# Interleaved expert slots: token rows loaded and stored by halves, and loaded from SP's queue

## The chip, the cores and the metric

The program runs on one core of one Trainium2 chip. A core has TensorE (PE: matmuls and transposes), VectorE (DVE), ScalarE (ACT), GpSimd (POOL) and SyncE (SP), which here only issues DMAs. Each engine has its own instruction stream, and semaphores tie them together; ScalarE and GpSimd issue DMAs too. All DMAs run on the same 16 DMA engines. SBUF, the working memory, has 128 partitions; HBM lies outside. The metric is device time in microseconds, from the slowest core, of which there is one.

## The reference

One step of a two-layer decoder trunk on 512 prompt tokens and 32 sample tokens (8 sequences of 4), with a model width of 1024, all in float32. Layer 0 mixes tokens with a convolution module, layer 1 with stick-breaking attention; after each stands a mixture of experts in two levels. Only that part is touched:

```python
def hier_moe(x, w_coarse, b_coarse, w_fine, b_fine, w_gate, w_up, w_down):
    coarse = (xt @ w_coarse) + b_coarse                 # 4 groups
    g_top, g_idx = lax.top_k(softmax(coarse), 1)
    fine = take_along_axis(einsum('nd,gde->nge', xt, w_fine) + b_fine, g_idx)
    e_top, e_idx = lax.top_k(softmax(fine), 2)          # 2 of the group's 8 experts
    ...
    h = silu(einsum('nd,edf->nef', xt, w_gate)) * einsum('nd,edf->nef', xt, w_up)
    y = einsum('nef,efd->nd', h * comb[:, :, None], w_down)
```

So each of the 544 tokens goes to 2 of 32 experts. An expert has three matrices of 1 MB: gate and up (1024 x 256) and down (256 x 1024).

## The kernel before

`stage_moe` runs once per layer. Tokens lie in five blocks (four of 128, one of 32). It has two phases, then a gather.

**Routing.** For each block TensorE finishes the mixer's output projection (`features`) and computes the router's logits, and VectorE chooses the experts (`choose`). TensorE then counts, with a triangular matrix, how many earlier tokens go to the same expert, and VectorE turns that rank into a row number (`place`, lines 926 to 932). GpSimd scatters the block's normalised rows with two indirect DMAs, one for each of a token's experts, to the HBM tensor `slots_in`: expert e, rank r at row 64 e + r. An expert has 64 such slots (`CAP`); a token of rank 64 or more goes to a far region of 512 rows for that expert.

**The experts, in 16 pairs.** Two experts together have 128 slots, which lie side by side in HBM. ScalarE issues the load of these 128 rows to one of two buffers (`rows_in`, line 836), always for two pairs ahead, after the gate of the running pair. TensorE transposes the rows (`turn_pair`, line 656), computes gate and up (line 651, each expert on its 64 columns), and down (line 668). VectorE and ScalarE copy the result out of PSUM into a buffer `yo`, and GpSimd stores it with one DMA to `slots_out` (line 710). SP streams the weights: a ring of four experts, that is of two pairs. `weights(g + 2)` is issued once gate and up of pair g are done, `weights_down(g + 2)` once its down projection is. Weights of pairs 0 and 1 are loaded ahead, those of pair 1 when `features` is done.

**The gather.** After all pairs GpSimd gathers each token's two result rows (line 1101), and VectorE adds them, weighted, to X. Between the phases each engine reads a flag and skips a loop for experts with more than 64 tokens; that loop isn't run with these inputs.

What sets the order is the instruction stream of each engine, written out by hand, and the semaphores. DMAs that one engine issues go to its own queue: SP's (q1 in the profile), ScalarE's (q10), GpSimd's (q0).

Of the kernel before, what the change touches and what calls it, by code (L numbers as in the profile page):

```python
# [12 lines left out]
F32 = mybir.dt.float32  # L13
# [28 lines left out]
CAP = 64  # L42
MAIN = NE * CAP
FAR = SEQ
assert TOK - CAP <= FAR
NROWS = MAIN + NE * FAR
RING = 4
# [39 lines left out]
class Kernel:  # L87


    def __init__(self, nc, ctx, dram):  # L90
        self.nc, self.ctx, self.d = nc, ctx, dram
        self.sems = []
        self.settled = nc.alloc_semaphore(name="waits_carried")
        self.X = self.sb("X", [P, NB, D])
        self.arena = self.sb("arena", [P, A_END])
        self.ident = self.sb("ident", [P, P])
        self.before = self.sb("before", [P, P])
        self.ones = self.sb("ones", [P, P])
# [11 lines left out]
        self.xs_dram = nc.dram_tensor("slots_in", [NROWS, D], F32, kind="Internal").ap()  # L110
        self.ys_dram = nc.dram_tensor("slots_out", [NROWS, D], F32, kind="Internal").ap()
        self.near = self.sb("near", [P, NB, 2], I32)
# [212 lines left out]
def stage_conv(K):  # L325
# [33 lines left out]
    with nc.Block() as block:  # L359
        @block.sync  # L360
        def _(sp):
# [4 lines left out]
            sp.dma_start(K.w2, d["conv_w_pw2"][0].rearrange("(k p) c -> p k c", p=P)).then_inc(K.s_w2, 16)  # L366
            sp.dma_start(K.xs_dram[0:MAIN].rearrange("(n p) c -> p n c", p=P), K.zero_rows.unsqueeze(1).to_broadcast([P, MAIN // P, D])).then_inc(K.s_zero, 16)
            sp.wait_ge(s["tail"], 4)
# [225 lines left out]
def stage_moe(K, layer, src, w, s_w, finish=None):  # L594
# [8 lines left out]
    K.s_wdown = [K.sem(f"{L}wdown{v}") for v in range(RING // 2)]  # L603
    s_rows = [K.sem(f"{L}rows{i}") for i in range(2)]
    s_store = [K.sem(f"{L}store{v}") for v in range(2)]
# [18 lines left out]
    ci, fi = (tmp(NB, 8).bitcast(U32) for _ in range(2))  # L624
    gi, pen, ef, jump = tmp(NB, 1), tmp(NB, NG), tmp(NB, 2), tmp(NB, 2)
    lm, m12, mine = tmp(NB, NE), tmp(NB, 2, NE), tmp(NB, 2, NE)
    rank, slot = tmp(NB, 2), tmp(NB, 2)
    before, ones = (tmp(P // 2).bitcast(BF16) for _ in range(2))
# [47 lines left out]
    with nc.Block() as block:  # L676
        @block.sync
        def _(sp):
# [4 lines left out]
            def weights_down(g):  # L683
                for q in range(2):
                    load_down(K, sp, layer, 2 * g + q, 2 * (g % 2) + q, K.s_wdown[g % 2])

            weights(0)
            weights_down(0)
            sp.wait_ge(s["y"], 2 * NB)
            weights(1)  # L690
            weights_down(1)
            for g in range(PAIRS - 2):
                sp.wait_ge(s["up"], g + 1)
                weights(g + 2)
                sp.wait_ge(s["out"], g + 1)
                weights_down(g + 2)

        @block.gpsimd
        def _(pool):
# [7 lines left out]
            for g in range(PAIRS):  # L707
                pool.wait_ge(s["ya"], g + 1)
                pool.wait_ge(s["yv"], g + 1)
                pool.dma_start(K.ys_dram[P * g:P * g + P, :], yo[g % 2]).then_inc(s_store[g % 2], 16)  # L710
            for v in range(2):
                pool.wait_ge(s_store[v], 8 * PAIRS)

        @block.tensor
        def _(pe):
# [68 lines left out]
            def turn_pair(g):  # L784
                pe.wait_ge(s_rows[g % 2], 16 * (g // 2 + 1))
                if g >= 2:
                    pe.wait_ge(s["ya"], g - 1)
                    pe.wait_ge(s["yv"], g - 1)
                v = g % 2
                turn_rows(xr[g % 2], K.ps[4 + 2 * v:6 + 2 * v]).then_inc(s["turned"], 1)  # L790

# [20 lines left out]
        def _(act):  # L812
# [20 lines left out]
            nc.scalar.activation(ex, ex, ACT.Exp).then_inc(s["exp"], 1)  # L833

            def rows_in(g):
                act.dma_start(xr[g % 2], K.xs_dram[P * g:P * g + P, :]).then_inc(s_rows[g % 2], 16)

            act.wait_ge(s["scattered"], 16 * 2 * NB)
            rows_in(0)
            rows_in(1)  # L840
            for g in range(PAIRS):
                v = g % 2
                act.wait_ge(s["gate"], g + 1)
                if g + 2 < PAIRS:
                    act.wait_ge(s["turned"], g + 1)
                    rows_in(g + 2)
                if g:
# [3 lines left out]
                if g >= 2:  # L851
                    act.wait_ge(s_store[v], 16 * (g // 2))
                nc.scalar.activation(yo[v][:, 0:512], K.ps[4 + 2 * v][:], ACT.Copy).then_inc(s["ya"], 1)  # L853

        @block.vector
        def _(dve):
# [6 lines left out]
            v.memset(ef, 0.0)  # L863
            v.memset(slot, 0.0)
            v.memset(cm, 0.0)
# [35 lines left out]
            def choose(b):  # L901
# [65 lines left out]
            for g in range(PAIRS):  # L967
# [13 lines left out]
                if g >= 2:  # L981
                    dve.wait_ge(s_store[p], 16 * (g // 2))
# [4 lines left out]
    turns = FAR // P  # L987
    Y = K.region(A_HN, NB, 2, D)
    with nc.Block() as block:
        @block.sync  # L990
        def _(sp):
            flag = reg(sp, K.over[0:1, 0:1], 1)
            with sp.If(flag > 0):
                sp.wait_ge(r["ready"], 1)
                with sp.Fori(0, NE) as e:
# [3 lines left out]
                    for c in range(turns):  # L999
                        n = turns * e + c  # L1000
                        sp.wait_ge(r["turned"], n + 1)
                        K.settle(sp)
                        sp.dma_start(xr[0], K.xs_dram[bass.ds(P * n + MAIN, P), :]).then_inc(r["in"], 16)

# [64 lines left out]
        def _(pool):  # L1069
            flag = reg(pool, K.over[0:1, 0:1], 1)  # L1070
            with pool.If(flag > 0):
                pool.sem_inc(r["stored"], 1)
                nc.gpsimd.memset(xr[1], 0.0).then_inc(r["zero"], 1)
                pool.wait_ge(r["zero"], 1)
                for i in range(turns * 2):
                    pool.dma_start(K.xs_dram[MAIN:].rearrange("(i n p) c -> i p n c", i=turns * 2, p=P)[i], xr[1].unsqueeze(1).to_broadcast([P, NE // 2, D])).then_inc(r["far"], 16)
                pool.wait_ge(r["far"], 16 * 2 * turns)
# [3 lines left out]
                pool.wait_ge(r["far"], 16 * 2 * turns + 32 * NB)  # L1081
                pool.sem_inc(r["ready"], 1)
                with pool.Fori(0, NE * turns) as n:
                    pool.wait_ge(r["ya"], n + 2)
                    pool.wait_ge(r["yv"], n + 2)
                    K.settle(pool)
                    pool.dma_start(K.ys_dram[bass.ds(P * n + MAIN, P), :], yo[0]).then_inc(r["store"], 16)
                    pool.wait_ge(r["store"], 16 * n + 16)
                    pool.sem_inc(r["stored"], 1)
                for b, rr in enumerate(ROWS):  # L1090
# [5 lines left out]
    with nc.Block() as block:  # L1096
        @block.gpsimd
        def _(pool):
            for b, rr in enumerate(ROWS):
                for j in range(2):  # L1100
                    pool.indirect_dma_start(Y[0:rr, b, j, :], None, K.ys_dram[0:MAIN], bass.IndirectOffsetOnAxis(ap=K.near[0:rr, b, j:j + 1], axis=0)).then_inc(s_g[b], 16)

# [693 lines left out]
```

## Time and profile before

| | |
|---|---|
| median of 3 runs | 1657.57 us (1650.23 to 1659.09) |
| the profiled execution | 1650.23 us, span 1648.0 us |
| mean granted TensorE clock | 0.881 |
| busy in the span | PE 75%, DVE 31%, ACT 20%, POOL 10% |
| moved | 337.50 MB, mean 205 GB/s |
| expert weights | 192 loads of 1 MB |

The profile is of one execution. Its span runs from the first to the last instruction. The page cuts it into 40 slices of 41.2 us and gives for each how busy the engines were and how many GB/s the DMA engines moved. Other views are tables: who waited for whom, busy time by windows, DMA traffic by queue, and instructions in order of time. The expert phase of layer 0 lies at about 370 to 652 us, that of layer 1 at about 1322 to 1604 us.

### The profile page before, as it was taken

The page shows a single profiled execution, that of the slowest core. Times are in us where ns is not written, and L with a number is a line of the kernel's source. Part 1 is how long each engine was busy: PE and PEld are TensorE (multiplying, and loading weights), DVE is VectorE, ACT ScalarE, POOL GpSimd, SP SyncE. Part 2 cuts the span into 40 slices and gives each one's busy share as a digit, 9 for nine tenths or more (in the row PEclk, how much of TensorE's full clock was granted, in tenths as well). Part 3 has the DMA queues.
Part 4 walks back from the last instruction along what each step waited for, and adds up shares of the span by engine and source line. Part 5 has one row for each costly group of instructions (what it writes and reads, how often), then busy time and mean ns, then how long its engine had stood idle before and what let it go on. Part 6 is the DMA issues. An engine that isn't in the chain of part 4 may idle for free. (4 is left out here: it accounts for less than half of the span.)

```text
span 1648.0 us, 16738 instructions
## 1 busy us (share of the span) xinstructions
PE 1240.4 (75%) x6380; PEld 773.0 (47%) x6380; DVE 505.2 (31%) x1052; ACT 332.0 (20%) x572; POOL 172.8 (10%) x189
## 2 busy tenths in 40 slices
PE   1899858949778776289997589988889587777770
PEld 0676634526344443168886354544445254344430
DVE  1188864332111111400002332237732411111114
ACT  1323423210000000200001233328731100000001
POOL 0445630010000000200000200000000100000002
PEclk9999979979888888589999798988999788888895
DMA  6111804067999996332234444512040669999975
GB/s 154 47 52 52 331 6 154 26 261 269 398 401 400 399 398 261 109 91 75 76 97 178 153 153 162 195 51 103 1 154 26 234 251 399 398 401 400 399 298 182
DMA packets 233963, 337.50 MB, mean 205 GB/s; under 512 B 17858, under 2 KB 189890, under 8 KB 233880
## 3 DMA queue, kind: packets, MB, share of 16 engines
q1 hardware_dynamic: 208712, 284.87, 48.0%
q0 software_dynamic: 9600, 34.61, 5.4%
q10 hardware_dynamic: 15584, 17.11, 2.9%
q8 instruction: 44, 0.72, 0.2%
q14 instruction: 23, 0.19, 0.0%
HBM read 295.55 MB, written 41.87 MB: 205 GB/s over the span
## 5 line engine op out<-in xcount | busy, mean ns | idle before, releaser
L651 PE MATMUL psum<-arena 128*64 128x256 f32 x2048 | 282.9, 445 | 100.9 <-DMA arena<-moe_w_up 97.8
L651 PEld LDWEIGHTS psum<-arena 128*64 128x64 f32 x2048 | 173.8, 162 | 221.9 <-DMA arena<-moe_w_up 120.7
L1180 PE MATMUL psum<-arena 128*128 128x272 f32 x768 | 179.0, 397 | 6.0 <-DMA arena<-sb_w_qkv 6.0
L1180 PEld LDWEIGHTS psum<-arena 128*128 128x128 f32 x768 | 147.7, 192 | 37.2 <-issue 6.3
L723 PE MATMUL psum<-arena 128*128 128x512 f32 (+1 forms) x320 | 142.4, 600 | 9.0 <-ACT arena L580 7.9
L668 PE MATMUL psum<-arena 128*64 128x512 f32 x512 | 116.9, 597 | 19.5 <-DVE arena L977 19.5
L407 PE MATMUL psum<-arena 128*128 128x272 f32 x512 | 121.8, 398 | 9.1 <-ACT arena L470 8.1
L973 DVE TENSOR_TENSOR arena<-arena,psum 128x256 f32<-128x256 f32 x32 | 13.5, 421 | 361.7 <-PE psum L651 361.7
L407 PEld LDWEIGHTS psum<-arena 128*128 128x128 f32 x512 | 98.1, 193 | 34.5 <-issue 14.8
L526 DVE SCALAR_TENSOR_TENSOR psum<-arena,vec,psum 128x512 f32<-128x512 f32 x138 | 92.9, 748 | 8.5 <-PE psum L417 8.4
L723 PEld LDWEIGHTS psum<-arena 128*128 128x128 f32 (+1 forms) x320 | 55.2, 177 | 84.5 <-issue 83.9
L710 POOL DMA_DIRECT2D slots_out<-arena x32 | 17.2, 538 | 569.5 <-DVE arena L983 569.5
L668 PEld LDWEIGHTS psum<-arena 128*64 128x64 f32 x512 | 40.5, 136 | 75.3 <-issue 75.3
L394 POOL TENSOR_TENSOR arena<-arena 128x512 f32<-128x512 f32 x56 | 71.2, 1272 | 7.3 <-POOL arena L394 0.5
L853 ACT ACTIVATE arena<-psum 128x512 f32<-128x512 f32 x32 | 19.1, 597 | 260.3 <-PE psum L668 260.3
L1404 PE MATMUL psum<-arena 128*64 128x512 f32 x128 | 63.4, 653 | 1.4 <-DVE arena L1433 1.4
L462 ACT ACTIVATE arena<-arena,vec 128x512 f32<-128x512 f32 x64 | 44.1, 718 | 99.8 <-POOL arena L394 84.8
L1203 DVE TENSOR_SCALAR arena<-psum 128x272 f32 x24 | 10.6, 442 | 174.5 <-PE psum L1180 174.5
L849 ACT ACTIVATE arena<-psum 128x256 f32<-128x256 f32 x32 | 12.3, 383 | 249.7 <-PE psum L651 249.7
L656 PE MATMUL psum<-ident,arena 128*128 128x128 f32 x256 | 36.7, 289 | 30.0 <-DMA arena<-slots_in 30.0
L1392 PE MATMUL psum<-ident,arena 128*128 128x128 f32 x256 | 38.6, 314 | 23.0 <-ACT arena L1447 21.6
L1686 DVE TENSOR_TENSOR_SCAN arena<-arena 128x384 f32<-128x384 f32 (+2 forms) x64 | 49.8, 810 | 4.8 <-ACT arena L1647 4.7
(231 smaller groups left out, 1270.9 us busy)
## 6 DMA issues: line engine op xcount, KB each, us to landing
arena<-moe_w_gate SPq DMA_DIRECT2D x64, 1024.0 KB, 13.0
arena<-moe_w_up SPq DMA_DIRECT2D x64, 1024.0 KB, 12.3
arena<-moe_w_down SPq DMA_DIRECT2D x64, 1024.0 KB, 11.7
arena<-slots_in ACTq DMA_DIRECT2D x32, 512.0 KB, 5.8
slots_out<-arena POOLq DMA_DIRECT2D x32, 512.0 KB, 6.8
arena<-cache_k SPq DMA_DIRECT2D x32, 512.0 KB, 5.5
arena<-cache_v SPq DMA_DIRECT2D x32, 512.0 KB, 5.2
arena<-sb_w_qkv SPq DMA_DIRECT2D x24, 512.0 KB, 3.5
```

The costliest lines, as they stand in the source:

```text
L394: nc.gpsimd.tensor_tensor(C3[ct % 2], prods[(NPOOL * ct) % 3] if i == 1 else C3[ct % 2], prods[(NPOOL * ct + i) % 3], ALU.add).then_inc(s[ ...
L407: last = nc.tensor.matmul(banks[n][:, 0:HALF], wt[ct % 2][:, k, h, :], HT[:, k, halves[n]], start=(k == 0), stop=(k == KT - 1))
L462: nc.scalar.activation(prods[n % 3], U[:, ct, j:j + SEQ], ACT.Copy, scale=K.vec[:, ct, V_DW + j:V_DW + j + 1]).then_inc(s["ready"], 1)
L526: ins = nc.vector.scalar_tensor_tensor(out=out, in0=x, scalar=wj, in1=y, op0=ALU.mult, op1=ALU.add)
L651: last = mat(K.ps[m][half[q], 0:FE], xe[:, k, q, :], (wg, wu)[m][u][:, k, :], start=(k == 0), stop=(k == KT - 1))
L656: last = nc.tensor.transpose(banks[k // 4][:, k % 4 * P:(k % 4 + 1) * P], rows[:, k * P:(k + 1) * P], K.ident[:])
L668: last = mat(K.ps[4 + 2 * v + n][half[q], :], hT[:, j * P + q * CAP:j * P + (q + 1) * CAP], wd[u][:, j, n * 512:(n + 1) * 512], start=(j = ...
L723: last = mat(K.ps[g % 4][0:r, :], src[:, k, b * P:b * P + r], w[:, k, n * 512:(n + 1) * 512], start=(k == 0), stop=(k == KT - 1))
L1180: last = nc.tensor.matmul(K.ps[2 * u + n][:, 0:HALF], wt[u][:, k, :], HT[:, k, n * HALF:(n + 1) * HALF], start=(k == 0), stop=(k == KT - 1))
L1392: last = nc.tensor.transpose(K.ps[TB[m % 3]][:, g * P:(g + 1) * P], kp[v][:, g, m * P:(m + 1) * P], K.ident[:])
L1404: mm(z[:, 0:PAST], qb[v][:, m * R:(m + 1) * R], KS[:, m, :], start=(m == 0), stop=(m == KT - 1))
L1686: last = nc.vector.tensor_tensor_scan(out[:, ::-1], src[:, ::-1], first_open[:, SEQ - n:SEQ][:, ::-1], 0.0, ALU.mult, ALU.max)
```

## The change

Expert e, rank r now lies at row 32 r + e of `slots_in` and `slots_out`, each expert having 640 rows (`EROWS`). The far region and the jump to it are gone. The slots of one expert are thus 32 rows (128 KB) apart, and a view `xs_rows[e, 0:64]` names them. The loads and the stores of a pair become two DMAs of 64 rows each, to or from 64 partitions. The loads move from ScalarE to SP, use three buffers, and are issued for three pairs ahead. `place` computes the row in one instruction.

```diff
-MAIN = NE * CAP
-FAR = SEQ
-NROWS = MAIN + NE * FAR
+EROWS = P * -(-TOK // P)
...
+    xs_rows = K.xs_dram.rearrange("(r e) c -> e r c", e=NE)
+    ys_rows = K.ys_dram.rearrange("(r e) c -> e r c", e=NE)
...
+            def rows_in(g):
+                for q in range(2):
+                    sp.dma_start(xr[g % 3][half[q], :], xs_rows[2 * g + q, 0:CAP, :]).then_inc(s_rows[g % 3], 16)
+
             weights(0)
             weights_down(0)
             sp.wait_ge(s["y"], 2 * NB)
             weights(1)
             weights_down(1)
+            sp.wait_ge(s["scattered"], 16 * 2 * NB)
+            for g in range(3):
+                rows_in(g)
             for g in range(PAIRS - 2):
                 sp.wait_ge(s["up"], g + 1)
                 weights(g + 2)
+                if g + 3 < PAIRS:
+                    rows_in(g + 3)
                 sp.wait_ge(s["out"], g + 1)
                 weights_down(g + 2)
...
-                pool.dma_start(K.ys_dram[P * g:P * g + P, :], yo[g % 2]).then_inc(s_store[g % 2], 16)
+                for q in range(2):
+                    pool.dma_start(ys_rows[2 * g + q, 0:CAP, :], yo[g % 2][half[q], :]).then_inc(s_store[g % 2], 16)
...
-                pe.wait_ge(s_rows[g % 2], 16 * (g // 2 + 1))
+                pe.wait_ge(s_rows[g % 3], 32 * (g // 3 + 1))
...
-            def rows_in(g):
-                act.dma_start(xr[g % 2], K.xs_dram[P * g:P * g + P, :]).then_inc(s_rows[g % 2], 16)
-
-            act.wait_ge(s["scattered"], 16 * 2 * NB)
-            rows_in(0)
-            rows_in(1)
             for g in range(PAIRS):
                 v = g % 2
                 act.wait_ge(s["gate"], g + 1)
-                if g + 2 < PAIRS:
-                    act.wait_ge(s["turned"], g + 1)
-                    rows_in(g + 2)
...
-                v.tensor_scalar(jump[x, b, :], ef[x, b, :], float(FAR - CAP), float(MAIN - CAP), ALU.mult, ALU.add)
...
                 do(v.tensor_reduce(rank[x, b, :].unsqueeze(2), mine[x, b], AX.X, ALU.add))
-                v.scalar_tensor_tensor(out=slot[x, b, :], in0=ef[x, b, :], scalar=float(CAP), in1=rank[x, b, :], op0=ALU.mult, op1=ALU.add)
-                do(v.scalar_tensor_tensor(out=jump[x, b, :], in0=rank[x, b, :], scalar=float(CAP), in1=jump[x, b, :], op0=ALU.is_ge, op1=ALU.mult))
-                do(v.tensor_tensor(slot[x, b, :], slot[x, b, :], jump[x, b, :], ALU.add))
-                v.tensor_copy(K.pos[x, b, :], slot[x, b, :]).then_inc(s["pos"], 1)
+                v.scalar_tensor_tensor(out=K.pos[x, b, :], in0=rank[x, b, :], scalar=float(NE), in1=ef[x, b, :], op0=ALU.mult, op1=ALU.add).then_inc(s["pos"], 1)
...
-            v.tensor_scalar(K.near[:], slot, MAIN - 1.0, None, ALU.min)
+            do(v.scalar_tensor_tensor(out=rank, in0=rank, scalar=float(NE), in1=ef, op0=ALU.mult, op1=ALU.add))
+            v.tensor_scalar(K.near[:], rank, NE * CAP - 1.0, None, ALU.min)
```

The skipped loop for overfull experts is rewritten for the same layout; it has five turns an expert instead of four.

How the streams stand, first SP's at the start of layer 0's expert phase: before, the weights of pair 1 are followed by those of pair 2.

```order
L586 DMA arena<-moe_w_gate 128x8x256
L586 DMA arena<-moe_w_up 128x8x256
L591 DMA arena<-moe_w_down 128x2x1024 x2
L586 DMA arena<-moe_w_gate 128x8x256
L586 DMA arena<-moe_w_up 128x8x256
L586 DMA arena<-moe_w_gate 128x8x256
L586 DMA arena<-moe_w_up 128x8x256
L591 DMA arena<-moe_w_down 128x2x1024 x2
```

The same place of SP's stream after the change.

```order
L583 DMA arena<-moe_w_gate 128x8x256
L583 DMA arena<-moe_w_up 128x8x256
L588 DMA arena<-moe_w_down 128x2x1024 x2
L688 DMA arena<-slots_in 64x1024 x6
L583 DMA arena<-moe_w_gate 128x8x256
L583 DMA arena<-moe_w_up 128x8x256
L583 DMA arena<-moe_w_gate 128x8x256
L583 DMA arena<-moe_w_up 128x8x256
L688 DMA arena<-slots_in 64x1024 x2
L588 DMA arena<-moe_w_down 128x2x1024 x2
```

Six half loads (pairs 0 to 2) stand between the weights of pair 1 and of pair 2, and then two in each pair, between gate and up weights and down weights.

GpSimd's stream in layer 1's expert phase before: the casts of two constants, ten scatters, one store a pair.

```order
L700 CAST arena<-before 128x128
L701 CAST arena<-ones 128x128
L706 DMA slots_in<-arena,pos 18432x1024 x10
L710 DMA slots_out<-arena 128x1024 x16
L676 UNCONDITIONAL_BRANCH
```

After the change.

```order
L708 CAST arena<-before 128x128
L709 CAST arena<-ones 128x128
L714 DMA slots_in<-arena,pos 20480x1024 x10
L719 DMA slots_out<-arena 64x1024 x32
L675 UNCONDITIONAL_BRANCH
```

The sixteen stores of 128 rows have become 32 of 64.

VectorE in layer 0, `place` of blocks 3 and 4 and the start of what follows, before.

```order
L926 TENSOR_TENSOR arena<-arena,psum 128x64
L928 TENSOR_REDUCE arena<-arena 128x2
L929 SCALAR_TENSOR_TENSOR arena<-arena 128x2
L930 SCALAR_TENSOR_TENSOR arena<-arena 128x2
L931 TENSOR_TENSOR arena<-arena 128x2
L932 CAST pos<-arena 128x2
L926 TENSOR_TENSOR arena<-arena,psum 32x64
L928 TENSOR_REDUCE arena<-arena 32x2
L929 SCALAR_TENSOR_TENSOR arena<-arena 32x2
L930 SCALAR_TENSOR_TENSOR arena<-arena 32x2
L931 TENSOR_TENSOR arena<-arena 32x2
L932 CAST pos<-arena 32x2
```

After the change.

```order
L924 TENSOR_TENSOR arena<-arena,psum 128x64
L926 TENSOR_REDUCE arena<-arena 128x2
L927 SCALAR_TENSOR_TENSOR pos<-arena 128x2
L924 TENSOR_TENSOR arena<-arena,psum 32x64
L926 TENSOR_REDUCE arena<-arena 32x2
L927 SCALAR_TENSOR_TENSOR pos<-arena 32x2
L941 SCALAR_TENSOR_TENSOR arena<-arena 128x10
L942 TENSOR_SCALAR near<-arena 128x10
```

Three instructions a block are gone behind the reduction, and one is added ahead of `near`.

## Rows read from the trace of the kernel before

**Rows 1.** The page: GB/s moved, in 40 equal slices of the span.

```profile
GB/s 154 47 52 52 331 6 154 26 261 269 398 401 400 399 398 261 109 91 75 76 97 178 153 153 162 195 51 103 1 154 26 234 251 399 398 401 400 399 298 182
```

**Rows 2.** Waits of PE: who for whom, us in total, times, longest.

```profile
PE psum L651 <- DMA arena<-moe_w_up: 97.8, 26, 5.5
...
PE psum L656 <- DMA arena<-slots_in: 30.0, 2, 15.0
```

**Rows 3.** Windows: PE, PEld, DVE, ACT, POOL busy us (x), PEclk, DMA share, GB/s.

```profile
408.00:426.00 18.00, 11.92 (x74) 6.43 (x74) 2.73 (x5) 0.98 (x2) 0.53 (x1) 0.81 1.06 400
...
498.00:516.00 18.00, 14.14 (x96) 7.89 (x94) 2.73 (x5) 0.98 (x2) 0.53 (x1) 0.90 1.06 399
```

**Rows 4.** DMA queues, 400 to 636 us: packets, MB, share of 16 engines.

```profile
q1 hardware_dynamic: 60606, 80.92, 92.4%
q0 software_dynamic: 1872, 6.82, 7.1%
q10 hardware_dynamic: 1728, 6.29, 6.5%
```

**Rows 5.** Timeline of POOL, 385 to 662 us: start, us, instruction, idle before it.

```profile
415.00 0.53 POOL L710 DMA_DIRECT2D slots_out<-arena  x1 [11.81 <-DVE arena L983]
...
638.95 0.53 POOL L710 DMA_DIRECT2D slots_out<-arena  x1 [19.32 <-DVE arena L983]
653.04 0.53 POOL L710 DMA_DIRECT2D slots_out<-arena  x1 [13.56 <-DVE arena L983]
661.07 1.01 POOL L1101 DMA_INDIRECT arena<-slots_out,near  x1 [7.49 <-PEq L1096]
```

**Rows 6.** DMA queues, 893.9 to 898.4 us (4.5 us), stores of k_rows and v_rows.

```profile
q1 hardware_dynamic: 462, 1.89, 102.0%
```

**Rows 7.** DMA queues, 898.4 to 900.5 us (2.1 us), the stores' end.

```profile
q1 hardware_dynamic: 199, 0.68, 101.0%
```

**Rows 8.** DMA queues, 5 to 10.5 us (5.5 us), the load of x_prompt.

```profile
q1 hardware_dynamic: 490, 1.97, 99.6%
```

**Rows 9.** Timeline of SP, 0 to 30 us: the issues behind x_prompt's.

```profile
3.67 0.49 SPq L212 DMA_DIRECT2D X<-x_sample  x1
4.20 0.43 SPq L213 DMA_DIRECT2D arena<-state_conv  x1
4.67 19.86 SPq L185 DMA_DIRECT2D arena<-conv_w_pw  x4
```

**Rows 10.** DMA queues, 10.8 to 15.4 us (4.6 us), mostly state_conv.

```profile
q1 hardware_dynamic: 310, 0.96, 103.7%
```

**Rows 11.** DMA queues, 1316 to 1318.5 us (2.5 us), last scatters of layer 1.

```profile
q1 hardware_dynamic: 135, 0.51, 49.5%
q0 software_dynamic: 161, 0.50, 49.0%
```

**Rows 12.** Timelines of POOL, ACT and PE, 355 to 371 us.

```profile
355.57 0.96 POOL L706 DMA_INDIRECT slots_in<-arena,pos  x1 [3.52 <-DVE pos L932]
356.83 0.96 POOL L706 DMA_INDIRECT slots_in<-arena,pos  x1 [0.30 <-issue]
...
359.27 0.86 POOL L706 DMA_INDIRECT slots_in<-arena,pos  x1 [0.30 <-issue]
367.11 0.82 ACTq L836 DMA_DIRECT2D arena<-slots_in  x2
370.38 0.88 PE L656 MATMUL psum<-ident,arena 128*128 128x128 f32 x3 [15.00 <-DMA arena<-slots_in]
```

**Rows 13.** Timeline of DVE, 353 to 355 us: `place` of block 3.

```profile
353.91 0.22 DVE L928 TENSOR_REDUCE arena<-arena 128x2 f32<-128x64 f32 x1
354.16 0.16 DVE L929 SCALAR_TENSOR_TENSOR arena<-arena 128x2 f32<-128x2 f32 x1
354.24 0.15 DVE L930 SCALAR_TENSOR_TENSOR arena<-arena 128x2 f32<-128x2 f32 x1
354.43 0.16 DVE L931 TENSOR_TENSOR arena<-arena 128x2 f32<-128x2 f32 x1
354.62 0.17 DVE L932 CAST pos<-arena 128x2 int32<-128x2 f32 x1
```

More of the change, by code:

```diff
@@ L109, in __init__ @@
         self.ps = [self.psum[:, 512 * i:512 * i + 512] for i in range(8)]
-        self.xs_dram = nc.dram_tensor("slots_in", [NROWS, D], F32, kind="Internal").ap()
-        self.ys_dram = nc.dram_tensor("slots_out", [NROWS, D], F32, kind="Internal").ap()
+        self.xs_dram = nc.dram_tensor("slots_in", [NE * EROWS, D], F32, kind="Internal").ap()
+        self.ys_dram = nc.dram_tensor("slots_out", [NE * EROWS, D], F32, kind="Internal").ap()
         self.near = self.sb("near", [P, NB, 2], I32)
@@ L603, in stage_moe @@
     K.s_wdown = [K.sem(f"{L}wdown{v}") for v in range(RING // 2)]
-    s_rows = [K.sem(f"{L}rows{i}") for i in range(2)]
+    s_rows = [K.sem(f"{L}rows{i}") for i in range(3)]
     s_store = [K.sem(f"{L}store{v}") for v in range(2)]
@@ L624, in stage_moe @@
     ci, fi = (tmp(NB, 8).bitcast(U32) for _ in range(2))
-    gi, pen, ef, jump = tmp(NB, 1), tmp(NB, NG), tmp(NB, 2), tmp(NB, 2)
+    gi, pen, ef = tmp(NB, 1), tmp(NB, NG), tmp(NB, 2)
     lm, m12, mine = tmp(NB, NE), tmp(NB, 2, NE), tmp(NB, 2, NE)
-    rank, slot = tmp(NB, 2), tmp(NB, 2)
+    rank = tmp(NB, 2)
     before, ones = (tmp(P // 2).bitcast(BF16) for _ in range(2))
@@ L709, in _ @@
                 pool.wait_ge(s["yv"], g + 1)
[L710 removed]
+                for q in range(2):
+                    pool.dma_start(ys_rows[2 * g + q, 0:CAP, :], yo[g % 2][half[q], :]).then_inc(s_store[g % 2], 16)
             for v in range(2):
[L712 removed]
+                pool.wait_ge(s_store[v], 16 * PAIRS)
         @block.tensor
@@ L789, in turn_pair @@
                 v = g % 2
-                turn_rows(xr[g % 2], K.ps[4 + 2 * v:6 + 2 * v]).then_inc(s["turned"], 1)
+                turn_rows(xr[g % 3], K.ps[4 + 2 * v:6 + 2 * v]).then_inc(s["turned"], 1)
             pe.wait_ge(s["exp"], 2)
@@ L851, in _ @@
                 if g >= 2:
-                    act.wait_ge(s_store[v], 16 * (g // 2))
+                    act.wait_ge(s_store[v], 32 * (g // 2))
                 nc.scalar.activation(yo[v][:, 0:512], K.ps[4 + 2 * v][:], ACT.Copy).then_inc(s["ya"], 1)
@@ L863, in _ @@
             v.memset(ef, 0.0)
-            v.memset(slot, 0.0)
+            v.memset(rank, 0.0)
             v.memset(cm, 0.0)
@@ L981, in _ @@
                 if g >= 2:
-                    dve.wait_ge(s_store[p], 16 * (g // 2))
+                    dve.wait_ge(s_store[p], 32 * (g // 2))
                 v.tensor_copy(yo[p][:, 512:D], K.ps[5 + 2 * p][:]).then_inc(s["yv"], 1)
@@ L986, in stage_moe @@
     r = {n: K.sem(f"{L}all_{n}") for n in names}
-    turns = FAR // P
+    turns = EROWS // P
     Y = K.region(A_HN, NB, 2, D)
@@ L999, in _ @@
                     for c in range(turns):
-                        n = turns * e + c
-                        sp.wait_ge(r["turned"], n + 1)
+                        sp.wait_ge(r["turned"], turns * e + c + 1)
                         K.settle(sp)
-                        sp.dma_start(xr[0], K.xs_dram[bass.ds(P * n + MAIN, P), :]).then_inc(r["in"], 16)
+                        sp.dma_start(xr[0], xs_rows[bass.ds(e, 1), P * c:P * c + P, :].rearrange("e r c -> (e r) c")).then_inc(r["in"], 16)
         @block.tensor
@@ L1074, in _ @@
                 pool.wait_ge(r["zero"], 1)
-                for i in range(turns * 2):
-                    pool.dma_start(K.xs_dram[MAIN:].rearrange("(i n p) c -> i p n c", i=turns * 2, p=P)[i], xr[1].unsqueeze(1).to_broadcast([P, NE // 2, D])).then_inc(r["far"], 16)
-                pool.wait_ge(r["far"], 16 * 2 * turns)
+                fills = NE * CAP // P
+                for i in range(1, turns * 2):
+                    pool.dma_start(K.xs_dram.rearrange("(i n p) c -> i p n c", i=turns * 2, p=P)[i], xr[1].unsqueeze(1).to_broadcast([P, fills, D])).then_inc(r["far"], 16)
+                pool.wait_ge(r["far"], 16 * (2 * turns - 1))
                 for b, rr in enumerate(ROWS):
@@ L1080, in _ @@
                         pool.indirect_dma_start(K.xs_dram, bass.IndirectOffsetOnAxis(ap=K.pos[0:rr, b, j:j + 1], axis=0), HN[0:rr, b, :], None).then_inc(r["far"], 16)
-                pool.wait_ge(r["far"], 16 * 2 * turns + 32 * NB)
+                pool.wait_ge(r["far"], 16 * (2 * turns - 1) + 32 * NB)
                 pool.sem_inc(r["ready"], 1)
[L1083 to L1089, printed above, removed]
+                with pool.Fori(0, NE) as e:
+                    for c in range(turns):
+                        pool.wait_ge(r["ya"], turns * e + c + 2)
+                        pool.wait_ge(r["yv"], turns * e + c + 2)
+                        K.settle(pool)
+                        pool.dma_start(ys_rows[bass.ds(e, 1), P * c:P * c + P, :].rearrange("e r c -> (e r) c"), yo[0]).then_inc(r["store"], 16)
+                        pool.wait_ge(r["store"], 16 * (turns * e + c) + 16)
+                        pool.sem_inc(r["stored"], 1)
                 for b, rr in enumerate(ROWS):
@@ L1100, in _ @@
                 for j in range(2):
-                    pool.indirect_dma_start(Y[0:rr, b, j, :], None, K.ys_dram[0:MAIN], bass.IndirectOffsetOnAxis(ap=K.near[0:rr, b, j:j + 1], axis=0)).then_inc(s_g[b], 16)
+                    pool.indirect_dma_start(Y[0:rr, b, j, :], None, K.ys_dram[0:NE * CAP], bass.IndirectOffsetOnAxis(ap=K.near[0:rr, b, j:j + 1], axis=0)).then_inc(s_g[b], 16)
         @block.scalar
```

3 lines of the change are left out of this document (1 added, 2 removed).

## The prediction

> **What bounds the kernel now.** I read the slices of the page first. In two stretches, one for each expert layer, the core moves 398 to 401 GB/s in slice after slice [rows 1]. The reader is to see a ceiling there, not a busy engine. The waits of TensorE say the same: 97.8 us in 26 waits for expert weights, and only 30.0 us in 2 waits for the token rows, 15 us at the start of each layer [rows 2]. The table by windows shows that inside the stretch the 16 DMA engines are busy all the time (share 1.06), while TensorE has 12 to 14 us of work in 18 [rows 3]. Over 236 us the traffic is three queues: weights at 92.4%, results going out (q0) at 7.1%, token rows coming in (q10) at 6.5% [rows 4]. So the second line of the change, by which rows are loaded three pairs ahead from another queue, can win nothing inside the loop: no pair but the first waits for rows. What counts there is what each byte costs a DMA engine. From pair 2 to pair 14 a pair takes (638.95 - 415.00) / 12 = 18.66 us [rows 5], for 6.29 MB of weights and 1.05 MB of rows.
>
> I express the price of a transfer as engine time per MB: share x window x 16 / MB. Row loads through q10 cost 6.5% x 236 x 16 / 6.29 = 39 us per MB, the results in q0 7.1% x 236 x 16 / 6.82 = 39 [rows 4]. Spread over 16 engines, a pair's 0.524 MB of rows in takes 1.28 us, and so does 0.524 MB out.
>
> **The change part by part.**
>
> *Rows in, by halves.* A load of 128 rows to 128 partitions becomes two loads of 64 rows to 64 partitions, one expert each, because an expert's rows now lie 32 rows apart. Bytes and row size stay. No row of this trace is a 64-partition transfer, so I look at its neighbours below 128. The last load ahead of the conv weights is state_conv, 240 rows into 120 partitions [rows 9]; while it runs, the DMA engines are busy 103.7% and move 0.96 MB in 4.6 us, 79.5 us per MB [rows 10]. The 128-partition load of x_prompt just ahead of it moved 1.97 MB in 5.5 us at the same full business, 44.5 per MB [rows 8]. On the way out, 128-partition rows of K and V cost 102.0% x 4.5 x 16 / 1.89 = 38.9 per MB [rows 6]; the stretch that ends with the 32 rows of v_rows_s costs 33.9 engine-us for 0.68 MB [rows 7], and with 0.55 MB of it at 38.9 the 0.13 MB in 32 partitions are left with 12.5, or 95 per MB. So transfers that leave partitions out take about twice as long a packet, with every engine busy all the while. The exception is one that is mixed with others: while the last 32-row scatters go out between weights that come in, q0 costs 49.0% x 2.5 x 16 / 0.50 = 39 per MB, the same as its neighbour q1 [rows 11].
>
> From this: half loads follow each other in SP's own queue, with nothing between, so they are like state_conv. The extra is 79.5 - 44.5 = 35 us per MB, 35 x 0.524 / 16 = 1.15 us a pair. Rows 0 to 2 are loaded ahead of the saturated stretch, rows 3 to 15 in it: 13 pairs x 1.15 x 2 layers = **+29.8 us**. Nothing hides it, since the stretch is bound by these engines. The bounds: 0, if 64 partitions are served as 128 are; and 95 - 39 = 56 per MB, 1.83 us a pair, +47.7 us.
>
> The Trainium skill has a reason for it ("SBUF — State Buffer", Door 1: The DMA port swizzle): DMA bandwidth depends on how many of 16 ports the partitions reach, and partitions 0 to 63 reach only the even eight, 64 to 127 the odd eight. By its port figure a half moves at 218 GB/s, 1.2 us more a pair in and as much out. By that rule, the trace agrees on size (state_conv at 210 GB/s), but the mixed scatter pays nothing.
>
> *Results out, by halves.* The same split on GpSimd's queue. These leave one after the other while SP's queue is never empty, in the other direction, as the mixed scatter did [rows 11]: I take 0. If they pay like rows 7 or 10, 14 pairs x 2 x 1.15 = +32.2 us; that is a rival. GpSimd issues one more DMA a pair, 0.53 us of an engine that has some 17 us free [rows 5]. After the last pair it is on the path: issue at 653.04, the gather starts at 661.07. The second issue comes 0.53 later at least, 1.26 at most (the pitch of two scatters, 356.83 less 355.57, [rows 12]); with 0.53 and the 0.30 between them seen there I take 0.83, **+1.7 us** for two layers.
>
> *The first pair.* TensorE stands 15.00 us until rows 0 land [rows 12]: last scatter issued at 359.27, rows loaded from 367.11, first transpose at 370.38. ScalarE's queue is replaced by SP's, which has nothing left to issue there but waits for the scatter too; TensorE waits for both halves. At the half rate that is 1.15 later: **+2.3 us** for both layers (bounds 0 and 3.7). ScalarE, busy some 1 us in 18 [rows 3], loses one DMA issue a pair: 0. The rows behind it: pair 1's and 2's, needed 10 us later.
>
> *Routing.* `place` loses three instructions of five behind the reduction, `choose` one. The reduction starts at 353.91 and the position is out at 354.79; now one instruction at 354.16 of 0.16 ends it at 354.32, 0.47 sooner [rows 13]. The last scatters stand behind place of block 3, and the logits of block 4 behind place of block 2, since VectorE works through without a pause; with 0.07 twice for the line in `choose` that is 1.07 us a layer at best. But the scatters share the engines with the weights of pair 1, and what is left of these now stands ahead of the rows in the same queue: 0 at worst. I take half, **-1.1 us**. The added instruction ahead of `near` lies under the 15 us wait: 0. The fallback for overfull experts is skipped, in either form: 0.
>
> *The new layout.* Row rank x 32 + expert instead of expert x 64 + rank. Scatter and gather go to scattered rows before and after. The loads and results step by 128 KB where they were contiguous. The gathers of before hit rows of many experts 256 KB apart, so such steps are not new; I take 0, and above it only a rival's share.
>
> **The sum.** +29.8 + 1.7 + 2.3 - 1.1 = +32.7 us. The profiled execution took 1650.2 (span 1648.0, 2.2 around it): 1682.9. It was the fastest of three, the median 1657.6 would give 1690.3. I take the middle, 1687.
>
> **The rivals.**
> 1. Halves in and out both pay. For it: v_rows_s is a store, and pays [rows 7]; a step of 128 KB might add to it. Against: rows 11. 32.2 more: 1719. The Trainium skill ("DMA: Bandwidth & Descriptors", Latency and other measured facts) names slow rates at row pitches that are large powers of two, from 2 MiB on clearly; at 512 KiB it has 207 GB/s against 214, so by it our pitch costs nearly nothing. No run here shows it.
> 2. No half pays, so the time is not slower. The mechanism: the engines run apart by some packets in the backlog of the weights, so that when one writes to the lower half its partner is in the upper half, and no place in SBUF is asked for twice. For it: rows 11, and a queue that is always full. Against: state_conv and v_rows_s also had full queues before them. Then only +1.7 - 1.1 = +0.6 is left: 1651 on the profiled run, 1658 on the median. It decides below 0.3 us a pair of the 1.15.
> 3. Faster: with rows in the weights' own queue the engines alternate between two queues, not three, and come nearer the 1.89 MB in 4.5 us = 420 GB/s of rows 6. At 400 to 420 a stretch of 250 us would give back 12, both layers 24: 1633. Against: q10 costs 39 per MB, no more than rows 6; the weights' short rows are what is dear, and they don't change.
>
> **How the numbers follow.** Forecast (loads pay, results don't) 0.50; rival 1 0.23; rival 2 0.19; rival 3 0.08. The forecast's own range is 1672 (half of the load's price) to 1702 (its upper bound). The range over all reaches down to rival 2 and up to rival 1: 1655 to 1718. About 0.5%, 8 us, is what a measurement of this kernel can tell from no change: slower by more 0.74 (the forecast, rival 1, and little of rival 2), within it 0.18, faster 0.08.
>
> **What would show it.** In the changed profile: the loads of slots_in (now in q1) and q0 in the saturated stretch. If I am right, a pair takes 18.66 + 1.15 = 19.8 us, the GB/s over the stretch falls from 399 to about 375 with the DMA share still full, and q0 stays at 39 us per MB. With rival 1 q0 rises towards 75 and a pair takes 21. With rival 2 the pitch stays at 18.7 and 399 GB/s. Waits for slots_in stay at two, each some 15 us; a wait for rows in any later pair would prove the queue order wrong. Most of the prediction falls if 64-partition loads cost 39 per MB.

## The result and the profile after

The changed kernel takes 1712.42 us (median of 4 runs, 1708.14 to 1718.1), that of before 1658.33 us beside it. The ratio is 1.0334, 95% interval 1.0282 to 1.0386: 54 us slower. The profiled execution of the changed kernel took 1702.48 us, its span is 1700.8, so 52.8 more than before.

The page's GB/s line answers to [rows 1]. The two plateaus of 398 to 401 have sunk to 357 to 368, and each is longer.

```profile
GB/s 149 45 50 73 299 6 149 50 240 351 359 361 357 361 367 277 106 87 74 74 106 167 140 196 190 158 99 1 1 148 50 245 368 363 365 358 359 362 253 171
```

The waits of TensorE (who waited for whom, us in total, times, longest) answer to [rows 2]. The wait for weights has grown by 45 us in as many waits. The token rows are still waited for only twice, so the queue order of the loads works as written.

```profile
PE psum L650 <- DMA arena<-moe_w_up: 143.1, 26, 7.7
...
PE psum L655 <- DMA arena<-slots_in: 32.3, 2, 16.2
```

The DMA table of the changed kernel, 420 to 650 us, answers to [rows 4]: kind, packets, MB, share of 16 engines. The engines are as busy as before and move less.

```profile
DMA packets 55998, 83.30 MB, mean 362 GB/s; under 512 B 1826, under 2 KB 46975, under 8 KB 55990
...
q1 hardware_dynamic: 54098, 76.99, 99.0%
q0 software_dynamic: 1892, 6.18, 6.7%
```

Here the price can be read. q0, the stores by halves, costs 6.7% x 230 x 16 / 6.18 = 40 engine-us per MB, as before (39). q1 now holds weights and rows: 99.0% x 230 x 16 = 3643 engine-us for 76.99 MB. The trace names 22 half loads issued in this window, 5.77 MB. The other 71.22 MB are weights; before they cost 92.4% x 236 x 16 / 80.92 = 43.1 per MB [rows 4], here 3070 in all. That leaves 573 for the rows, **99 engine-us per MB in place of 39**, if the weights themselves are charged as before. It is a remainder, and so an estimate.

The timeline of GpSimd (start, us, instruction, idle before it) answers to [rows 5].

```profile
414.26 1.06 POOL L719 DMA_DIRECT2D slots_out<-arena  x2 [11.35 <-DVE arena L979]
...
661.74 1.06 POOL L719 DMA_DIRECT2D slots_out<-arena  x2 [21.26 <-DVE arena L979]
676.67 1.06 POOL L719 DMA_DIRECT2D slots_out<-arena  x2 [13.86 <-DVE arena L979]
687.43 1.03 POOL L1098 DMA_INDIRECT arena<-slots_out,near  x1 [9.71 <-PEq L1093]
```

A pair takes (661.74 - 414.26) / 12 = 20.62 us instead of 18.66, and from the last store to the gather it is 10.76 us instead of 8.03. Layer 1 shows the same. Counted along GpSimd's stores in both layers, the 52.8 us lie here:

| stretch | layer 0 | layer 1 |
|---|---|---|
| pair 2 to pair 14 | +23.5 | +21.5 |
| pair 14 to pair 15 | +0.8 | +5.4 |
| last store to the gather | +2.7 | +2.6 |
| issue of pair 1's weights to the third store | +0.1 | +0.1 |

The rest, -3.9 us, lies outside these stretches, 3.4 of it between the first gather and the issue of pair 1's weights in layer 1 (630.3 us instead of 633.7). That is within what this stretch does by itself: over the twelve kernels profiled here this stretch, which no edit was aimed at, took between 630.3 and 648.2 us.

### The profile page after: what moved, and what is told of

The parts are those of the page before. It is cut to its first block and busy times, and to the rows that moved or that the text cites. A ratio compares the mean times of both kernels' runs of the same rounds, so it can differ in the third digit from the quotient of the medians.

```text
span 1700.8 us, 16762 instructions
## 1 busy us (share of the span) xinstructions
PE 1243.0 (73%) x6380; PEld 772.4 (45%) x6380; DVE 501.1 (29%) x1014; ACT 332.2 (20%) x572; POOL 189.5 (11%) x221
## 5 line engine op out<-in xcount | busy, mean ns | idle before, releaser
L650 PE MATMUL psum<-arena 128*64 128x256 f32 x2048 | 288.6, 451 | 146.2 <-DMA arena<-moe_w_up 143.1
L719 POOL DMA_DIRECT2D slots_out<-arena x64 | 34.2, 538 | 607.3 <-DVE arena L979 607.3
L1200 DVE TENSOR_SCALAR arena<-psum 128x272 f32 x24 | 10.6, 440 | 174.8 <-PE psum L1177 174.8
L655 PE MATMUL psum<-ident,arena 128*128 128x128 f32 x256 | 36.7, 289 | 32.3 <-DMA arena<-slots_in 32.3
```

The source lines that it names most:

```text
L650: last = mat(K.ps[m][half[q], 0:FE], xe[:, k, q, :], (wg, wu)[m][u][:, k, :], start=(k == 0), stop=(k == KT - 1))
L655: last = nc.tensor.transpose(banks[k // 4][:, k % 4 * P:(k % 4 + 1) * P], rows[:, k * P:(k + 1) * P], K.ident[:])
```

## The experiments

**Is it the step of 128 KB in HBM?** The half loads read rows side by side:

```diff
-                    sp.dma_start(xr[g % 3][half[q], :], xs_rows[2 * g + q, 0:CAP, :]).then_inc(s_rows[g % 3], 16)
+                    sp.dma_start(xr[g % 3][half[q], :], K.xs_dram[P * g + CAP * q:P * g + CAP * q + CAP, :]).then_inc(s_rows[g % 3], 16)
```

> The changed kernel, but each half load reads 64 rows that lie side by side in HBM (rows 128 g + 64 q on) in place of 64 rows that are 128 KB apart; it reads the wrong rows, everything else is as changed. Theory A (a load into 64 partitions keeps the DMA engines about twice as long, whatever it reads): nothing changes, 1712 us, 3.3% above before, a pair takes 20.6 us. Rival B (the 128 KB step in HBM is what costs): the loads are at 39 engine-us per MB again, a pair takes 18.7 us, and the time is within 0.5% of before, 1658 to 1664 us.

1714.09 us, ratio to before 1.0372 (1.0302 to 1.0442); 363 GB/s, a pair takes 20.4 us in layer 0. The step in HBM costs nothing; rival B falls.

**Do the stores pay?** One store of 128 partitions in place of two:

```diff
-                for q in range(2):
-                    pool.dma_start(ys_rows[2 * g + q, 0:CAP, :], yo[g % 2][half[q], :]).then_inc(s_store[g % 2], 16)
+                pool.dma_start(K.ys_dram[P * g:P * g + P, :], yo[g % 2]).then_inc(s_store[g % 2], 16)
```

> The changed kernel, but each pair's result is stored by one DMA of 128 partitions to 128 rows side by side; the gather then fetches other rows, all else is as changed. Theory A (the loads alone pay; q0 costs 40 engine-us per MB in the changed kernel as before): 1709 to 1712 us, at most the 2 us of the last stores less. Rival C (the stores by halves pay as the loads do): half of the 54 us go, about 1685 us.

1710.88 us, ratio 1.0341 (1.0268 to 1.0414); still 363 GB/s, and a pair takes 20.4 us. The stores by halves cost nothing in the loop; rival C falls. In the trace the time from the last store to the gather falls from 10.8 to 8.2 us, so they do pay there, where they run alone.

How much of that is a transfer's price shows in the DMA queues around the last store of layer 0: before, 653.5 to 656.5 us (3.0 us), and then in the changed kernel, 676.7 to 681 us (4.3 us).

```profile
q0 software_dynamic: 144, 0.52, 43.3%
```

```profile
q0 software_dynamic: 160, 0.52, 49.4%
```

One full store alone costs 43.3% x 3.0 x 16 / 0.52 = 40 engine-us per MB, two half stores alone 49.4% x 4.3 x 16 / 0.52 = 65. The 25 more are 0.8 us, the second issue is 0.53. The other 1.4 us of the 2.7 pass after the stores' last packet (7.1 us from it to the gather instead of 5.6), and no run shows why.

**Is it 64 partitions, or which 64?** The same DMAs, all to partitions 32 to 95:

```diff
-                for q in range(2):
-                    sp.dma_start(xr[g % 3][half[q], :], xs_rows[2 * g + q, 0:CAP, :]).then_inc(s_rows[g % 3], 16)
+                sp.dma_start(xr[g % 3][32:96, :], xs_rows[2 * g, 0:CAP, :]).then_inc(s_rows[g % 3], 16)
+                sp.dma_start(spare[g % 3][32:96, :], xs_rows[2 * g + 1, 0:CAP, :]).then_inc(s_rows[g % 3], 16)
```

> The changed kernel, but both loads of 64 rows go to partitions 32 to 95, the second into a spare buffer; the partitions outside keep old data, so the experts compute on wrong rows. Same number, size, order, queue and HBM rows of the DMAs. Theory A with its reason (the 16 engines that serve partitions 0 to 63 share eight ways into SBUF, while 32 to 95 are served by all sixteen): the loads cost about 40 engine-us per MB again, a pair takes 18.7 us, 1658 to 1664 us. Rival D (a 64-row DMA is dear by its size or number, wherever it lands): nothing changes, 1712 us, 20.6 us a pair.

1659.48 us, ratio 1.0033 (1.0004 to 1.0061). The DMA table of this kernel, 420 to 630 us:

```profile
DMA packets 57205, 83.79 MB, mean 399 GB/s; under 512 B 1821, under 2 KB 48426, under 8 KB 57197
...
q1 hardware_dynamic: 55384, 77.74, 99.0%
q0 software_dynamic: 1813, 5.92, 7.0%
```

The share is the same, but it is 399 GB/s again, and q1 costs 99.0% x 210 x 16 / 77.74 = 42.8 per MB, where the weights alone cost 43.0 before. A pair takes 18.5 us. Number, size, order and HBM addresses of the DMAs are those of the change, so none of these is the cause: which partitions a transfer reaches decides, not how many. This is the run that settles the case. By the table of ports in the Trainium skill ("SBUF — State Buffer", Door 1: The DMA port swizzle), partitions 0 to 63 and 64 to 127 reach eight ports each, and 32 to 95 all sixteen. The trace agrees on which are dear: 362 GB/s by halves, 399 in the middle.

**Do still narrower loads cost more?** Four loads of 32 partitions a pair:

```diff
+                    for i in range(2):
+                        sp.dma_start(xr[g % 3][CAP * q + 32 * i:CAP * q + 32 * i + 32, :], xs_rows[2 * g + q, 32 * i:32 * i + 32, :]).then_inc(s_rows[g % 3], 16)
```

> The changed kernel with each half load cut again, into two of 32 rows to 32 partitions. Theory A with its reason (32 neighbouring partitions lie at the same eight ways as 64): packets are as long as with halves, a pair takes 20.6 us and the time stays at 1710 to 1716 us. Rival (each cut doubles the price of what is left, or each further DMA has a price): the loads' extra of 2.0 us a pair at least doubles, 1750 us or more.

1722.41 us, ratio 1.0396 (1.0366 to 1.0426), 361 GB/s, 20.7 us a pair. The rate is that of the halves, as theory A said. The time is 6 us above the range it gave. The trace puts that outside the loop: the profiled execution is 20.6 us longer than that of the changed kernel, and 14.2 of these lie between the first gather and the routing of layer 1 (644.5 us instead of 630.3), under 3 in the two expert phases.

**Why are the stores free? First: does a queue of its own help the loads?** The half loads go back to ScalarE's queue, two pairs ahead as before:

```diff
             for g in range(PAIRS):
                 v = g % 2
                 act.wait_ge(s["gate"], g + 1)
+                if g + 2 < PAIRS:
+                    rows_in(g + 2)
```

> The changed kernel, but the two half loads of a pair are issued by ScalarE after the gate of the pair two before, in its own queue (q10), as the load of before was. In HBM, size and partitions they are the half loads of the change. It asks why the stores by halves pay nothing. Theory M (mixing: a queue of its own lets each DMA engine alternate between a row packet and a weight packet, so that half the time it leaves the shared way alone): the loads stop paying, 399 GB/s, 1660 to 1666 us. Theory W (direction: the weights write SBUF, and so do the loads, while the stores read it; the engines of one shared way then still have more to write than it takes): the loads still pay at least half of their 2 us a pair, 1685 to 1712 us.

1688.57 us, ratio 1.0218 (1.0177 to 1.0259). The DMA queues of this kernel, 420 to 630 us:

```profile
DMA packets 53270, 78.69 MB, mean 375 GB/s; under 512 B 1728, under 2 KB 44872, under 8 KB 53261
...
q1 hardware_dynamic: 49790, 67.21, 89.0%
q10 hardware_dynamic: 1759, 5.77, 10.6%
q0 software_dynamic: 1712, 5.57, 6.5%
```

The rows cost 10.6% x 210 x 16 / 5.77 = 62 per MB in q10, not 39, and the weights in the other queue pay too: 89.0% x 210 x 16 / 67.21 = 44.5 where it was 43.0 in the same window of before. In a pair that is 23 x 0.524 / 16 = 0.75 and 1.5 x 6.29 / 16 = 0.59, together 1.3 us, and the pair takes 1.4 more (20.03). At most a third of the price goes. Theory M, by which it should all have gone, falls; the time lies in the range of theory W.

**Then: one half in each queue.** SP loads the lower 64 partitions, ScalarE the upper:

```diff
+            def rows_in(g):
+                act.dma_start(xr[g % 3][half[1], :], xs_rows[2 * g + 1, 0:CAP, :]).then_inc(s_rows[g % 3], 16)
```

> The changed kernel, but the load of the upper 64 partitions of a pair is issued by ScalarE in its own queue, that of the lower 64 by SP as in the change. Theory W (what counts is that packets to one half of SBUF's partitions come from all engines at once): the lower halves still pay in SP's queue, the upper ones pay less or nothing among the weights, 1670 to 1700 us. Theory M: the upper ones pay nothing, and the lower ones all of theirs, about 1686 us. If the two halves cover for each other: 1660 us.

1706.53 us, ratio 1.03 (1.0259 to 1.0342), 20.3 us a pair in layer 0 and 20.6 in layer 1. Above all the ranges given. In 420 to 630 us q10 costs 3.9% x 210 x 16 / 2.62 = 50 per MB, so the upper halves do pay less there. But q1 costs 95.0% x 210 x 16 = 3192 engine-us for 68.22 MB, 259 more than at 43.0 per MB, or 1.6 us a pair: the price is now charged in SP's queue, and the trace can't say whether to the lower halves or to the weights. The halves don't cover for each other.

**Last: stores in the weights' queue.** Built on the kernel of the next section, with one load a pair:

```diff
+            def store(g):
+                sp.wait_ge(s["ya"], g + 1)
+                sp.wait_ge(s["yv"], g + 1)
+                for q in range(2):
+                    sp.dma_start(ys_rows[PAIRS * q + g, 0:CAP, :], yo[g % 2][half[q], :]).then_inc(s_store[g % 2], 16)
...
                 weights_down(g + 2)
+                store(g)
```

> The kernel with pairs g and g + 16, one load of 128 rows and stores by halves (1664 us), but the two half stores of a pair are issued by SP, behind the down weights of pair g + 2, in the weights' own queue. It computes the whole reference. Theory X (a half transfer pays in a queue where its packets stand together, whichever its direction; stores were free because they had a queue of their own): a pair takes about 2 us more, 20.4 us, and the time is 1705 to 1715 us. Theory Y (stores are free because they read SBUF while everything else writes it): a pair stays at 18.5 us, 1664 to 1670 us.

1660.3 us, ratio 1.0011 (0.9995 to 1.0027). Its DMA table, 420 to 630 us, all in one queue:

```profile
DMA packets 57556, 83.78 MB, mean 399 GB/s; under 512 B 1654, under 2 KB 48951, under 8 KB 57548
...
q1 hardware_dynamic: 57548, 83.65, 106.0%
```

The time is 4 us below what theory Y gave. A pair takes 18.4 us, and theory X falls: half stores with no queue of their own still cost nothing in the loop. With the ScalarE run before it, this says that direction matters more than mixing. A half load pays among loads that write SBUF too; a half store does not pay among them. Part of the 4 us is the end of the phase: from the last copy to the gather it is 8.4 us here, 12.0 with the same stores from GpSimd, and 9.3 before. The last two halves alone cost 62 engine-us per MB here too (36.8% x 5.5 x 16 / 0.52, 652 to 657.5 us), so most of GpSimd's longer end is not this price.

**A mend: pair the experts 16 apart.** With pairs (g, g + 16) the 128 slots of a pair lie at one step of 64 KB, and one DMA to 128 partitions fetches them:

```diff
+    xs_pairs = K.xs_dram.rearrange("(n g) c -> g n c", g=PAIRS)
...
-                for q in range(2):
-                    sp.dma_start(xr[g % 3][half[q], :], xs_rows[2 * g + q, 0:CAP, :]).then_inc(s_rows[g % 3], 16)
+                sp.dma_start(xr[g % 3], xs_pairs[g, 0:P, :]).then_inc(s_rows[g % 3], 16)
```

> The changed kernel with the pairs formed from experts g and g + 16. The 128 rows of such a pair lie at one step of 64 KB, so one DMA of 128 partitions loads them, still in SP's queue and three pairs ahead; VectorE sorts the two experts' columns apart when it copies the transposed rows. Stores stay by halves. It computes the whole reference. Theory A: the loads are at 39 engine-us per MB, a pair takes 18.7 us, and 1656 to 1662 us, no different from before by more than 0.3%. Rival B (step in HBM): still 15 us or more above before. If a queue shared with the weights were what costs: 1712.

1663.69 us, ratio 1.0055 (1.0022 to 1.0088), 399 GB/s in the stretch. Nearly all of the loss is back, but the time is 0.25% above what theory A allowed. The timeline of GpSimd shows where (columns as above):

```profile
635.93 1.06 POOL L723 DMA_DIRECT2D slots_out<-arena  x2 [16.88 <-DVE arena L983]
655.32 1.06 POOL L723 DMA_DIRECT2D slots_out<-arena  x2 [18.32 <-DVE arena L983]
666.04 1.03 POOL L1102 DMA_INDIRECT arena<-slots_out,near  x1 [9.66 <-PEq L1097]
```

The last store is still by halves and alone (10.7 us to the gather), and the last pair takes 19.4 us where it took 14.1. Pairs 2 to 14 took 18.5 us instead of 18.66. The end is tested by storing with one DMA too:

```diff
+                pool.dma_start(K.ys_dram[P * g:P * g + P, :], yo[g % 2]).then_inc(s_store[g % 2], 16)
...
+            do(v.scalar_tensor_tensor(out=rank, in0=ef, scalar=float(P), in1=rank, op0=ALU.mult, op1=ALU.add))
+            do(v.tensor_scalar(ef, ef, float(PAIRS), float(CAP - P * PAIRS), ALU.is_ge, ALU.mult))
+            do(v.tensor_tensor(rank, rank, ef, ALU.add))
```

> The kernel with pairs g and g + 16 and one load of 128 rows, and now also one store of 128 partitions per pair, to 128 rows side by side in HBM; the row that the gather fetches is worked out from expert and rank by two more small VectorE instructions, which lie under the wait for the scatters. It computes the whole reference. Theory A: the end of each expert phase, from the last store to the first gather, falls back from 10.7 us to 8.0 us as before, and the kernel is 5 us below the one with stores by halves, at 1656 to 1660 us, no different from before by more than 0.3%. If the stores by halves cost nothing even at the end: it stays at 1663.

1663.06 us, ratio 1.0031 (1.0014 to 1.0048). In the trace the end falls to 8.10 us as expected, 657.82 to 665.92. The median doesn't show it: it lies above the range given, where the rival expected it. The last pair is still long. TensorE's rows for its gate and up projection say why. First the kernel with one store, then that of before:

```profile
641.41 9.85 PE L651 MATMUL psum<-arena 128*64 128x256 f32 x64 [4.40 <-DMA arena<-moe_w_up]
```

```profile
639.35 7.13 PE L651 MATMUL psum<-arena 128*64 128x256 f32 x64 [1.68 <-DMA arena<-moe_w_up]
```

It stood 4.4 us instead of 1.7 ahead of the last pair, and then took 2.7 us longer for the same 64 matmuls. The window of the one-store kernel over the first 5 us of these matmuls (last columns: granted clock, DMA share, GB/s):

```profile
641.40:646.40 5.00, 4.99 (x24) 2.86 (x26) 0.00 (x0) 0.00 (x0) 0.00 (x0) 0.50 0.77 315
```

In before, the window 639.35 to 646.48 us has a granted clock of 1.00. After the longer idle time the clock had gone from the level of 2.4 GHz to that of 1.2. The run that puts the rows ahead of the weights tests this:

```diff
+                if g + 3 < PAIRS:
+                    rows_in(g + 3)
                 weights(g + 2)
-                if g + 3 < PAIRS:
-                    rows_in(g + 3)
```

> The kernel with one load and one store a pair (pairs g and g + 16), and now the rows of pair g + 3 are issued ahead of the weights of pair g + 2 instead of behind them. It computes the whole reference. Theory K: that kernel is 6 us above before because its last pair waits 4.3 us for weights where before it waited 1.7, and then computes at a granted clock of 0.55 to 0.7 in place of 1.0, 2.7 us longer, in each layer; the wait is longer because the last row load lies between the weights of pairs 14 and 15. With the rows first the wait shrinks by the 1.3 us of a row load, gate and up of the last pair take 7.1 us as before, and the kernel is at 1655 to 1658 us, level with before or up to 2 us below. Rival: the 6 us lie elsewhere, and it stays at 1663.

1659.73 us, ratio 1.0012 (0.9993 to 1.003). The last pair of layer 0 in this kernel:

```profile
638.84 7.13 PE L651 MATMUL psum<-arena 128*64 128x256 f32 x64 [2.04 <-DMA arena<-moe_w_up]
```

The wait is 2.0 us, the matmuls take 7.13 us, and the pair 14.4 (638.09 to 652.53). From the third store to the last it is 238.4 and 238.0 us in the two layers, where the one-store kernel took 240.9 in both. So the place of one row load in SP's stream was worth some 5 us in all. The longer wait itself had cost nothing, since pairs 2 to 14 took 2.6 and 2.2 us less than before; what was lost is what the lower clock took from the last pair. The median fell by 3.3 us. The time came out 2 us above the range given, and is level with before. No version beat it.

## Why the prediction held, and where its steps missed

Its time, 1687, lay 25 us low. The forecast's own range, 1672 to 1702, missed; the range over all rivals, 1655 to 1718, held the 1712 only because it took in rival 1. Slower was forecast at 0.74 and came. A pair takes 20.6 and 20.4 us where 19.8 was said, and the stretch runs at 362 GB/s where 375 was said. Point by point:

- **The bound.** Right. The stretch stayed bound by the DMA engines (share 1.06, as in [rows 3]), nothing hid the dearer transfers, and loading the rows earlier won nothing in the loop.
- **Rows in, by halves.** That half loads are dear with every engine busy was right, the size wrong, and this is the term that failed: 1.15 us a pair, +29.8. Measured: 1.96 us a pair in layer 0 and 1.79 in layer 1, +45 between pair 2 and pair 14 alone. That is outside the upper bound of 1.83 for layer 0. The price by the remainder was 99 engine-us per MB, and 39 before: 60 x 0.524 / 16 = 1.98, which fits. The prediction had 79.5 from state_conv [rows 10], and then took off the 44.5 of the cold start [rows 8] rather than 39. Both were too kind. Part of the price can also fall on the weights beside the rows, as in the ScalarE run, where they cost 44.5 for 43.0; the rows of state_conv couldn't show that.
- **The reason for it.** The reason read from the rows, that transfers which leave partitions out are dear, is too wide: the loads to partitions 32 to 95 leave out half of them and cost nothing extra. And state_conv, from which the term was sized, fills 120 partitions, of both halves, so it is no half load; why it is dear no run shows, and that its price gave most of a half's was luck. The port figure of the Trainium skill ("SBUF — State Buffer", Door 1: The DMA port swizzle) gave 1.2 us more a pair in and as much out. Measured are 1.8 to 2.0 in and nothing out in the loop, so of the figure the trace bears out only that halves are dear, on the way in.
- **Results out, by halves.** Right in the loop: 40 per MB in q0, and the full stores gained nothing there. The reason given was incomplete. It named both the queue and the direction; the run with stores in SP's queue leaves the direction. Rival 1, whose 1719 is nearest to the time, had the wrong cause.
- **The last stores.** +1.7 was forecast, +5.3 measured. The step counted the second issue (0.53 us, with the 0.30 between two) and forgot that these stores run alone, like v_rows_s [rows 7], and so pay a price by halves, 65 engine-us per MB for 40, 0.8 us a layer. Another 1.4 us a layer come after the last packet and stay unexplained. The full store brings it all back (8.1 and 8.2 us).
- **The first pair.** +2.3 forecast for the longer wait; the two waits grew from 30.0 to 32.3 us. From the first row load's issue to the first transpose it is 4.63 us instead of 3.27 in layer 0 and 4.55 instead of 3.33 in layer 1, +2.6.
- **Routing.** -1.1 forecast as half of what was possible. From the issue of pair 1's weights to the last scatter it is 15.58 us where it was 16.67, and to the first row load 23.46 where it was 24.51: the whole 1.05 a layer came through, about -2.1. With the first pair's +2.6 that leaves little, in the table above +0.1 a layer.
- **The new layout in HBM.** 0, right for loads and stores in the loop: rows side by side gave no gain. For scatter and gather no run isolates it.
- **Not foreseen.** The last pair of layer 1 took 5.4 us more than before. TensorE waited 4.09 us ahead of it and computed gate and up in 9.92 us rather than 7.13, as in the one-store kernel (the row below). The granted clock over the first 5 us is 0.50. That the longer wait comes from the row load which now stands between the weights of pairs 14 and 15 is shown for the pairs 16 apart, where moving it took the wait away; for the changed kernel it is inferred.

```profile
1638.49 9.92 PE L650 MATMUL psum<-arena 128*64 128x256 f32 x64 [4.09 <-DMA arena<-moe_w_up]
```

- **Rival 2** needed the engines to drift so that the two halves never met. They don't: 362 GB/s. **Rival 3**, a gain from one queue less, has nothing for it: the kernels with full loads in SP's queue run at 399 or 400, like before, and none is faster than before.

What stays open: why a half store is free among loads but pays alone, and why GpSimd goes on 1.4 us later behind two half stores. Direction was isolated only in the loop. In the ends of the phases and in [rows 7] the stores that run alone pay. Also open is why one half in each queue gained so little, and why a half load costs 2.5 times as much and not twice.

## What to carry to other kernels

Before cutting a transfer, look at which partitions each piece reaches, not only at bytes, row length and count. Here a load to partitions 0 to 63 followed by one to 64 to 127 took some 2.5 times the DMA engine time of one load to all 128 (an estimate, 99 engine-us per MB against 39), while 64 rows to partitions 32 to 95 cost nothing extra; and where the DMA engines are the bound, that is the time. If a layout forces two pieces, see whether another pairing gives the 128 rows one common step: pairing experts 16 apart removed the cut at no price in the loop.

When a load is moved in a queue, look at the last turn of the loop. A wait of a few us more can cost, besides the wait, a lower clock behind it.

## What the runs showed of the hardware

- With the loads in SP's queue the stretch runs at 362 GB/s when they are to partitions 0 to 63 and 64 to 127, at 361 when they are to 32 partitions each, and at 399 when they are to partitions 32 to 95, as with 128. I had expected the middle partitions to be free, but not to the last GB/s.
- Half stores cost 39 to 42 engine-us per MB among loads, in their own queue. Alone at the end of a phase they cost 65 (62 from SP's queue), where a full store alone costs 40, and from GpSimd they make the end 2.6 to 2.7 us longer.
- Half loads in one queue make the weights in another dearer: 44.5 against 43.0 engine-us per MB.
- Row steps of 128 KB and of 64 KB in HBM cost nothing against rows side by side.
- In the last pair the 64 matmuls of gate and up take 7.13 us after a wait of 0.2 to 2.5 us, 8.5 to 8.8 us after one of 2.7 to 3.9 us, and 9.8 to 10.0 us after one of 4.1 to 4.4 us; in the latter the granted clock is 0.50 over the first 5 us.
